# Merge, output projection and second norm as one pipeline, with the samples' RWKV step on TensorE inside it

## The chip, the cores and the metric

The kernel runs on all eight cores of one Trainium2 chip. Each core takes one prompt (2048 tokens) and four of the 32 samples (one token each); the cores exchange nothing. The metric is the device time of the slowest core in microseconds. Engine names: PE is TensorE (PEld its weight loads), DVE VectorE, ACT ScalarE, POOL GpSimd, SP SyncE, which here only issues DMAs.

## The reference, cut to what matters

One layer of a hybrid decoder: dilated window attention and RWKV-7 time mixing on the same normalised input, merged by sigmoid gates, an output projection, a residual, a second RMS norm, and a SwiGLU feed-forward (D_FF is 2816, 22 tiles of 128) with a final norm. D_MODEL is 1024, with 16 RWKV heads of 64.

```
def rwkv7_time_mix(p, prev, wkv0, lw):
...
    xm = pf + (shifted - pf) * lw['mu_shift']
    r, k, v, xw, xa, xg = split_cols(xm, [B_WIDTH] * 3 + [DECAY_LORA, AAA_LORA, GATE_LORA])
...
    def step(S, inp):
        r_t, w_t, k_t, v_t, kk_t, a_t = inp
        sa = jnp.einsum('bhij,bhj->bhi', S, -kk_t)
        S = (S * w_t[:, :, None, :] + sa[..., None] * (kk_t * a_t)[:, :, None, :]
             + v_t[..., None] * k_t[:, :, None, :])
        return S, jnp.einsum('bhij,bhj->bhi', S, r_t)
...
    out = (yn + bonus.reshape(Bn, T, B_WIDTH)) * gate
    return out, p[:, -1], S_last
...
    y_a = o_a @ lw['w_proj_a']
    y_b = o_b @ lw['w_proj_b']
    merged = jax.nn.sigmoid(gate_a.astype(jnp.float32)) * y_a + jax.nn.sigmoid(gate_b.astype(jnp.float32)) * y_b
    out = (merged @ lw['w_out']).astype(h.dtype)
...
def trunk_layer(x, pos, kv_bufs, shift_prev, wkv_prev, lw):
    mix, new_kv, shift_last, wkv_last = hybrid_mixer(rms_norm(x, lw['norm_mix']), pos, kv_bufs, shift_prev, wkv_prev, lw)
    x = x + mix
    hn = rms_norm(x, lw['norm_ffn'])
    ffn = (jax.nn.silu(hn @ lw['w_gate']) * (hn @ lw['w_up'])) @ lw['w_down']
    return x + ffn, new_kv, shift_last, wkv_last
```

## The kernel before, in words

Every engine runs a list written out by hand, in seven phases. After a phase each engine drains and waits until all five have reached the same point (`end_phase`, wait at L163). The phases, with T for 2048 tokens in NB = 16 tiles of 128 rows, and NS = 4 samples:

- A normalises the input and transposes it; B is the attention, for the samples too; D is the RWKV of the prompt, a loop over t = 0 to 40 whose last rounds only drain it. B's last DMA on SP's queue writes the samples' attention columns, `oaS`, to HBM (L454), and SP waits for it to land before the phase ends. At D's end POOL starts the loads of E1's weights `Wpa`, `Wpb` and `Wg` (L1037 to L1040).
- E1 is the merge. Chunks of 512 tokens (four, and then a fifth of the four samples), and in a chunk eight groups, one for each 128 of the 1024 channels. A group is 28 matmuls (L1912) into four PSUM results: gate a and gate b from `hc1` (8 matmuls each), `y_a` from `qc1` (4), `y_b` from `oc1` (8). ACT takes two sigmoids (L1925), DVE two products (L1937) and a sum (L1939) into `mT`. SP loads the chunks of `hc1`, `qc1` and `oc1` from HBM (L1888), the first two right at the start of the phase.
- After each group stands a slice of the samples' RWKV step (`X_tensor`, `X_scalar`, `X_vector`): transposes of `shs` and `praw`, fp32 matmuls (L1701) for the low-rank parts, the gate and sums over a head, and the state step itself on DVE. For that step the five vectors of a sample go to HBM and come back spread over the partitions in `bcx` (L1689). The step's result `osb` goes to HBM (L1694), and the fifth chunk is loaded from there.
- E2 goes over 17 row tiles (the last has the 4 samples): 16 matmuls of the output projection (L1984), the residual on DVE (L2003, two halves), the sum of squares on ACT (L197), mean on DVE, square root on ACT, reciprocal and scaling on DVE (L220), 8 transposes on PE (L234) and a copy by ACT into `hF`. The residual rows go to HBM for later.
- E3 is the feed-forward's first half: 22 tiles f, and for each the five chunks (512, 512, 512, 512, 4 columns) with 8 matmuls for gate and 8 for up (L2045). E4 is its second half: 17 row tiles of 44 matmuls (L2084), residual, final norm as in E2, and the store of y; the tile of 4 rows comes last.

## Time and profile before

The profiled execution took 2735.65 us; the two timed runs shown have a median of 2735.19 (2723.33 to 2747.05). The trace is that of the slowest core, whose first to last instruction spans 2733.9 us; the other cores' spans lie between 2703.9 and 2733.9. Times within the trace count from the span's start.

| stretch of the slowest core | from | to | us |
|---|---|---|---|
| end of D to E1's first matmul | 1833.8 | 1858.3 | 24.5 |
| E1, four chunks of the prompt | 1858.3 | 2116.3 | 258.0 |
| E1, to the end of the samples' chunk | 2116.3 | 2148.2 | 31.9 |
| E2 | 2148.2 | 2249.7 | 101.5 |
| E3 | 2249.7 | 2564.8 | 315.1 |
| E4, PE's part | 2565.8 | 2727.4 | 161.6 |

PE is busy for 82% of the span, DVE 50%, ACT 38%, POOL 15%. An operation's row gives start, duration, engine, line, result <- operands and how many instructions it merges; in brackets stands the idle time of the engine just before and who ended it. A fp32 matmul shows as two instructions.

### The profile page before, as it was taken

What the parts mean: (1) busy time and instruction counts of PE and PEld (TensorE: products, weight loads), DVE (VectorE), ACT (ScalarE), POOL (GpSimd) and SP (SyncE); (2) the same over time, 40 slices, a digit from 0 to 9 for tenths busy, and PEclk for the clock granted to TensorE, in tenths of its full rate; (3) what the DMA queues carried; (4) which work ended last, traced back from release to release, by engine and by line L of the source; (5) the groups of instructions that cost most, each with busy time, mean ns of one, the idle gap of its engine ahead of it and who ended that gap; (6) DMA issues with size and microseconds to landing.
All of it is one profiled execution on the core that took longest, in us unless ns stands there. A gap on an engine that the chain in (4) does not pass through costs nothing.

```text
span 2733.9 us, 62203 instructions; the slowest of 8 cores (2703.9 to 2733.9 us)
## 1 busy us (share of the span) xinstructions
PE 2232.5 (82%) x23657; PEld 1230.2 (45%) x23657; DVE 1360.6 (50%) x2352; ACT 1039.3 (38%) x2373; POOL 421.2 (15%) x592
## 2 busy tenths in 40 slices
PE   2899998784678877788888887756898579999999
PEld 1554544331245554455555555523444234444443
DVE  3666657673466666566777665422244242111233
ACT  5565665442234544354555443401111241111111
POOL 0343233332111111111111111000010001111000
PEclk9999999886778898899999887858899799999999
DMA  8825127632100025320000007112131754554232
GB/s 204 202 89 134 44 65 115 91 49 26 52 17 18 4 22 29 15 35 21 8 22 8 6 6 88 33 40 66 40 98 35 155 167 58 58 59 56 46 108 93
DMA packets 153074, 169.88 MB, mean 62 GB/s; under 512 B 77580, under 2 KB 123052, under 8 KB 151752
## 3 DMA queue, kind: packets, MB, share of 16 engines
q1 hardware_dynamic: 66048, 114.99, 15.8%
q0 software_dynamic: 86736, 50.92, 15.7%
q8 instruction: 196, 3.21, 0.5%
q14 instruction: 94, 0.77, 0.1%
HBM read 160.59 MB, written 48.57 MB: 77 GB/s over the span
## 4 chain that ended last, share of the span: by engine, by line
PE 53%; DVE 15%; issue 12%; ACT 9%; DMA 7%; POOL 2%; DVEq 1%; SPq 1%; another core or an unknown queue 0%; ACTq 0%; POOLq 0%
PE ps L1074 20%; PE ps L2045 12%; PE ps L2084 6%; PE ps L1912 5%; PE ps L477 4%; ACT t_tmix L1376 2%; DVE t_G L1479 2%; DVE t_nr L750 2%; ACT t_Pq L639 2%; PE ps L1984 1%; DMA t_oc<-obT_scr 1%; DMA t_bcx<-xr_scr 1%; POOL t_kb L707 1%; DMA t_Axst<-x 1%; DVE t_NW L1629 1%
## 5 line engine op out<-in xcount | busy, mean ns | idle before, releaser
L1074 PE MATMUL ps<-t_hc,t_Wr 128*128 128x512 bf16 (+1 forms) x960 | 251.7, 413 | 60.1 <-DMA t_bo<-bo 33.7
L477 PE MATMUL ps<-t_W,t_hT 128*128 128x512 bf16 x768 | 191.8, 400 | 8.7 <-ACT t_Vr L675 4.1
L2061 DVE TENSOR_TENSOR t_actT<-t_sgl,ps 128x512 bf16<-128x512 f32 (+1 forms) x110 | 62.1, 580 | 254.8 <-PE ps L2045 254.4
L1912 PE MATMUL ps<-t_hc,t_Wg 128*128 128x512 bf16 (+1 forms) x640 | 135.6, 365 | 64.3 <-DMA t_oc<-obT_scr 53.7
L1376 ACT ACTIVATE t_tmix<-ps,t_mu_c 128x512 f32<-128x512 f32 (+1 forms) x120 | 82.6, 688 | 273.4 <-PE ps L1074 197.8
L1074 PEld LDWEIGHTS ps<-t_hc,t_Wr 128*128 128x128 bf16 (+1 forms) x960 | 95.1, 106 | 182.0 <-issue 104.6
L2045 PE MATMUL ps<-t_hF,t_WG 128*128 128x512 bf16 (+1 forms) x880 | 175.5, 338 | 0.6 <-ACTq L163 0.6
L2045 PE MATMUL ps<-t_hF,t_WU 128*128 128x512 bf16 (+1 forms) x880 | 174.6, 337 | 0.0
L1074 PE MATMUL ps<-t_NW,t_Lt 64*64 64x128 bf16 (+1 forms) x2560 | 103.0, 226 | 82.8 <-DVE t_NW L1629 32.4
L639 ACT ACTIVATE t_Pq<-ps,t_nm 128x256 bf16<-128x256 f32 (+1 forms) x384 | 158.6, 442 | 16.8 <-DVE t_mx L758 9.4
L2084 PE MATMUL ps<-t_Wd,t_actT 128*128 128x512 bf16 (+1 forms) x748 | 161.7, 379 | 0.8 <-DVEq L163 0.8
L2054 ACT ACTIVATE t_sgl<-ps 128x512 f32<-128x512 f32 (+1 forms) x110 | 56.4, 512 | 254.1 <-PE ps L2045 254.1
L648 ACT COPY t_Pk<-ps 128x1024 bf16<-128x1024 bf16 (+1 forms) x96 | 82.3, 857 | 185.0 <-PE ps L526 178.4
L1074 PEld LDWEIGHTS ps<-t_NW,t_Lt 64*64 64x64 bf16 x2560 | 81.3, 119 | 128.2 <-issue 127.4
L1472 ACT CAST t_NW<-ps 128x512 bf16<-128x512 f32 x128 | 75.5, 590 | 152.0 <-PE ps L1074 151.9
L477 PEld LDWEIGHTS ps<-t_W,t_hT 128*128 128x128 bf16 x768 | 91.2, 125 | 79.8 <-issue 25.1
L1912 PEld LDWEIGHTS ps<-t_hc,t_Wg 128*128 128x128 bf16 x640 | 57.5, 106 | 136.0 <-issue 88.3
L1629 DVE TENSOR_TENSOR t_NW<-ps,t_NW 128x512 bf16<-128x512 f32 x128 | 87.7, 685 | 57.2 <-ACT t_NW L1472 38.4
L2045 PEld LDWEIGHTS ps<-t_hF,t_WG 128*128 128x128 bf16 x880 | 75.1, 98 | 84.7 <-issue 2.3
L2045 PEld LDWEIGHTS ps<-t_hF,t_WU 128*128 128x128 bf16 x880 | 75.1, 98 | 84.0 <-issue 1.6
L2084 PEld LDWEIGHTS ps<-t_Wd,t_actT 128*128 128x128 bf16 (+1 forms) x748 | 72.5, 97 | 89.6 <-issue 1.3
L1013 POOL COPY t_carry<-t_tmix 128x1 f32<-128x1 f32 (+1 forms) x120 | 21.9, 183 | 585.9 <-ACT t_tmix L1376 583.3
(362 smaller groups left out, 4617.0 us busy)
## 6 DMA issues: line engine op xcount, KB each, us to landing
t_hc<-hT_scr SPq DMA_DIRECT2D x12, 1024.0 KB, 8.2
kv_p<-t_kv SPq DMA_DIRECT2D x21, 512.0 KB, 2.6
num_scr<-t_nr SPq DMA_DIRECT2D x32, 264.0 KB, 2.8
...
```

The source lines that it names most:

```text
L477: ins = pe.matmul(pb[M1_ if j == 1 else M0_], lhsT=hT[:, kc, tok0:tok0 + d * 127 + 1:d], rhs=W3[k % 2][j][:, kc, :], start=(kc == 0), stop ...
L639: ins = a.activation(out=Pq[u][:, hh, c0:256], in_=pb[4 + 2 * u + hh % 2][:, hh // 2 * 256 + c0:hh // 2 * 256 + 256], func=AF.Exp, scale=0 ...
L648: a.copy(out=Pk[u][:, :, k0:2, :], in_=pbh[T0_].rearrange("p (h k q) -> p h k q", h=4, k=2)[:, :, k0:2, :]).then_inc(*BA.by("PT", b, u))
L1074: return pe.matmul(out, lhsT=lhsT, rhs=rhs, start=start, stop=stop, skip_group_check=True)
L1376: a.activation(out=tmix[i % 2][0:wide(lt), 1:513], in_=pb[bk][0:wide(lt), :], func=AF.Identity, scale=mu_c[0:wide(lt), ct:ct + 1]).then_in ...
L1472: a.copy(out=NW[:, :, 0, :], in_=S01[:, :, 0, :]).then_inc(*DA.by("N", p, k))
L1629: v.tensor_tensor(out=dst, in0=S01[:, :, 1, :], in1=NW[:, :, 1, :], op=ALU.add).then_inc(*DV.by("W", p, k))
L1912: ins = pe.matmul(pb[k % 6][:, 0:n_], lhsT=W[:, kc, c0:c0 + 128], rhs=src[s_][:, kc, 0:n_], start=(kc == 0), stop=(kc == nk - 1), skip_gro ...
L2045: ins = pe.matmul(pb[2 * (i % 2) + j][:, 0:n_], lhsT=W[f % 2][:, kc, :], rhs=hF[:, kc, hc0:hc0 + n_], start=(kc == 0), stop=(kc == 7), ski ...
L2054: a.activation(out=sgl[i % 2][:, 0:n_], in_=pb[2 * (i % 2)][:, 0:n_], func=AF.Silu).then_inc(*FA.by("silu", i))
L2061: v.tensor_tensor(out=actT[:, i // 5, oc0:oc0 + n_], in0=sgl[i % 2][:, 0:n_], in1=pb[2 * (i % 2) + 1][:, 0:n_], op=ALU.mult).then_inc(*FV. ...
L2084: ins = pe.matmul(pb[2 * (i % 2) + hf][0:nrow(i), :], lhsT=actT[:, f, i * 128:i * 128 + nrow(i)], rhs=Wd[:, f, hf * 512:(hf + 1) * 512], s ...
```

## The change

E1 to E4 become one phase E without barriers; the barrier after D stays.

- The four prompt chunks run as before, but the four results of a group have one PSUM bank each (0 to 3) in place of six that rotate. From the second chunk on, every second group is followed on PE by the 16 matmuls of `out_proj` for a tile of the chunk before, and by the transposes of the tile before that. DVE, ACT and POOL do the residual, the squares, the root and the scaling of these tiles between their parts of the groups. After the fourth chunk come eight groups of 4 columns for the samples, with the last four tiles of 128 rows and the samples' tile between them; those are the drain of the pipeline.
- The samples' step moves into the eight groups of the first chunk, between the second and third result of a group (and after the first or fourth, for the low-rank parts and the gate). In place of rows sent through HBM, PE spreads v and reads the state with 16 matmuls of 64x64 each (`spread_v`, `state_read`), and 16 more give the output (`state_out`); DVE keeps five operations of 512 columns for a sample. The inputs come in the layout in which they are used, so the transposes of `shs` and `praw` go. `oaS` and `osb` stay in SBUF.
- In D, SP loads at t = 33 `ssT`, `bones`, the state `Sn` and the first `qc1`, at t = 36 the first `hc1` and `oc1`, each behind waits.
- Reciprocal roots become an addition and a power of -0.5 on POOL (`row_root`).
- The feed-forward's chunks have 411, 411, 410, 410 and 410 columns. In its second half the tile of 4 rows comes second, and the last tile has 128 rows.

The core of the diff, with functions in full only where they are new:

```diff
-            s.wait_ge(*BV.to("oaS"))
-            s.dma_start(out=qT_d[:, :, T:T + NS], in_=oaS[:]).then_inc(d_spill, 16)
...
+                if t == 33:
+                    s.wait_ge(*DP.to("y", 27))
+                    s.wait_ge(*DP.to("proj", NU - 1, 11))
+                    s.dma_start(out=ssT[:], in_=ssT_d).then_inc(d_xs[0], 16)
+                    s.dma_start(out=bones[:], in_=bones_d).then_inc(d_xs[1], 16)
+                    s.dma_start(out=Sn[:], in_=swkv_d).then_inc(d_xs[1], 16)
+                    s.dma_start(out=qc1[0][:], in_=qT_d[:, :, 0:512]).then_inc(d_in[0], 16)
+                if t == 36:
+                    s.wait_ge(*DP.to("BK", NU - 1))
+                    s.dma_start(out=hc1[0][:], in_=hT_d[:, :, 0:512]).then_inc(d_in[0], 16)
+                    for i in range(2):
+                        s.wait_ge(d_ob[i], 160)
+                    s.dma_start(out=oc1[0][:], in_=obT_d[:, :, 0:512]).then_inc(d_in[0], 16)
...
+            def spread_v(b):
+                for a_ in range(8):
+                    for hp in range(2):
+                        ins = mm(pb[PT_][half(hp), a_ * 64:(a_ + 1) * 64], xm[half(hp), 16 + a_, b:b + 1].broadcast_to([64, 64]), ident[half(hp), half(hp)])
+                ins.then_inc(*XP.by("v", b))
+            def state_read(b):
+                for a_ in range(8):
+                    for hp in range(2):
+                        ins = mm(pb[PO + b % 2][half(hp), a_ * 64:(a_ + 1) * 64], kkx[half(hp), a_, b:b + 1].broadcast_to([64, 64]), Sn[half(hp), b, a_, :])
+                ins.then_inc(*XP.by("sa", b))
+            def state_out(b):
+                pe.wait_ge(*XV.to("S", b))
+                for a_ in range(8):
+                    for hp in range(2):
+                        ins = mm(A_[half(hp), 160 + a_ * NS + b:161 + a_ * NS + b], Sn[half(hp), b, a_, :], xm[half(hp), a_, b:b + 1])
+                ins.then_inc(*XP.by("y", b))
...
+            if j == 1 and 2 <= i <= 4:
+                b = i - 1
+                state_read(b)
+                state_out(b - 1)
+                spread_v(b)
...
+                v.wait_ge(*XP.to("v", b))
+                tt_(tvk[:], pb[PT_].rearrange(p8, a=8), over64(k2x[:, :, b])).then_inc(*XV.by("vk", b))
+                v.wait_ge(*XP.to("sa", b))
+                tt_(tsa[:], pb[PO + b % 2].rearrange(p8, a=8), over64(bx[:, :, b])).then_inc(*XV.by("sab", b))
+                tt_(S_, S_, over64(wx[:, :, b])).then_inc(*XV.by("S0", b))
+                settled("S0", b)
+                tt_(S_, S_, tsa[:], ALU.add).then_inc(*XV.by("S1", b))
...
+        def row_root(p, n, i):
+            r = nrow(i)
+            p.wait_ge(*n.A.to("sq", i))
+            p.tensor_scalar(out=n.ss[0:r, 2 * i + 1:2 * i + 2], in0=n.ss[0:r, 2 * i:2 * i + 1], scalar1=1e-6, scalar2=None, op0=ALU.add).then_inc(*n.G.by("me", i))
+            p.wait_ge(*n.G.to("me", i))
+            p.tensor_tensor(out=n.ss[0:r, 2 * i + 1:2 * i + 2], in0=n.ss[0:r, 2 * i + 1:2 * i + 2], in1=mhalf[0:r, 0:1], op=ALU.pow).then_inc(*n.G.by("rc", i))
...
+        def row_scale(v, n, i, bufs):
+            r = nrow(i)
+            v.wait_ge(*n.G.to("rc", i))
+            if i == n.first:
+                v.wait_ge(n.d_g, 16)
+            v.scalar_tensor_tensor(out=n.hb[bufs % 2][0:r, :], in0=n.x[bufs % 4][0:r, :], scalar=n.ss[0:r, 2 * i + 1:2 * i + 2], in1=n.g_bc[0:r, :],
+                                   op0=ALU.mult, op1=ALU.mult).then_inc(*n.V.by("hb", i))
...
+        def rows_T_pe(pe, i):
+            r = nrow(i)
+            pe.wait_ge(*nF.V.to("hb", i))
+            if i:
+                pe.wait_ge(*nF.A.to("hT", i - 1))
+            else:
+                pe.wait_ge(*XV.to("vk", 3))
+            for kc in range(8):
+                ins = pe.transpose(pbh[PT_][:, kc * 128:kc * 128 + r], nF.hb[i % 2][0:r, kc * 128:(kc + 1) * 128], identb[0:r, 0:r])
+            ins.then_inc(*nF.P.by("T", i))
...
+        def out_proj(pe, i):
+            ch, n_ = i // 4, nrow(i)
+            if i == 0:
+                pe.wait_ge(*XV.to("os"))
+                pe.wait_ge(d_e2, 32)
+            if i == NB:
+                pe.wait_ge(*EV.to("smerge", 7))
+            elif i % 4 == 0:
+                pe.wait_ge(*EV.to("merge", ch * 8 + 7))
+            for hf in range(2):
+                if i:
+                    pe.wait_ge(*nF.V.to("res", i - 1, hf))
+                for kc in range(8):
+                    src = mT[ch % 2][:, kc, i % 4 * 128:i % 4 * 128 + 128] if i < NB else mTs[:, kc, :]
+                    ins = pe.matmul(pb[PO + hf][0:n_, :], lhsT=src, rhs=Wout[:, kc, hf * 512:(hf + 1) * 512], start=(kc == 0), stop=(kc == 7), skip_group_check=True)
+                ins.then_inc(*nF.P.by("proj", i, hf))
...
+        def gated(pe, key, i, m, n_, srcs, before_):
+            for j, (W, c0, src, nk) in enumerate(((Wg, m * 128, srcs[0], 8), (Wg, 1024 + m * 128, srcs[0], 8), (Wpa, m * 128, srcs[1], 4), (Wpb, m * 128, srcs[2], 8))):
+                if before_ is not None:
+                    sgk, gk, bi = before_
+                    pe.wait_ge(*(EA.to(sgk, bi, j) if j < 2 else EV.to(gk, bi, j - 2)))
+                for kc in range(nk):
+                    ins = pe.matmul(pb[j][:, 0:n_], lhsT=W[:, kc, c0:c0 + 128], rhs=src[:, kc, 0:n_], start=(kc == 0), stop=(kc == nk - 1), skip_group_check=True)
+                ins.then_inc(*EP.by(key, i, j))
+                if key == "m" and i < 8:
+                    X_tensor(pe, i, j)
...
+        def fchunk(c):
+            return (411, 411 * c) if c < 2 else (410, 822 + 410 * (c - 2))
...
+        def E_tensor(pe):
+            pe.wait_ge(d_xs[1], 16 * 2)
+            for ch in range(4):
+                pe.wait_ge(d_in[ch % 2], 48 * (ch // 2 + 1))
+                if ch == 0:
+                    pe.wait_ge(d_e1, 128)
+                for m in range(8):
+                    i = ch * 8 + m
+                    gated(pe, "m", i, m, 512, (hc1[ch % 2], qc1[ch % 2], oc1[ch % 2]), ("sg", "g", i - 1) if i else None)
+                    if ch and m % 2:
+                        b = (ch - 1) * 4 + m // 2
+                        out_proj(pe, b)
+                        if b:
+                            rows_T_pe(pe, b - 1)
+            pe.wait_ge(*XV.to("os"))
+            for m in range(8):
+                gated(pe, "s", m, m, NS, (hxs, oaS, osb), ("ssg", "sgm", m - 1) if m else ("sg", "g", 31))
+                if m % 2:
+                    b = 12 + m // 2
+                    out_proj(pe, b)
+                    rows_T_pe(pe, b - 1)
+            out_proj(pe, NB)
+            rows_T_pe(pe, NB - 1)
...
+        def E_vector(v):
+            X_vector(v, -1, False)
+            for i in range(32):
+                ch, m = divmod(i, 8)
+                u = i % 2
+                b = (ch - 1) * 4 + m // 2
+                if i < 8:
+                    X_vector(v, i, False)
+                for j, t_ in enumerate((sga[u], sgb[u])):
+                    v.wait_ge(*EA.to("sg", i, j))
+                    v.wait_ge(*EP.to("m", i, 2 + j))
+                    v.tensor_tensor(out=t_[:], in0=t_[:], in1=pb[2 + j], op=ALU.mult).then_inc(*EV.by("g", i, j))
+                    if j == 0 and ch and b >= 1:
+                        if m % 2 == 0:
+                            scale_rows(v, b - 1)
+                v.wait_ge(*EV.to("g", i, 1))
+                if ch >= 2 and m == 0:
+                    v.wait_ge(*nF.P.to("proj", (ch - 2) * 4 + 3, 1))
+                v.tensor_tensor(out=mT[ch % 2][:, m, :], in0=sga[u][:], in1=sgb[u][:], op=ALU.add).then_inc(*EV.by("merge", i))
+                if i < 8:
+                    X_vector(v, i, True)
+                if ch and m % 2:
+                    row_add(v, nF, b, b, PO)
...
+            for m in range(8):
+                u = m % 2
+                for j, t_ in enumerate((sga[u], sgb[u])):
+                    v.wait_ge(*EA.to("ssg", m, j))
+                    v.wait_ge(*EP.to("s", m, 2 + j))
+                    v.tensor_tensor(out=t_[:, 0:NS], in0=t_[:, 0:NS], in1=pb[2 + j][:, 0:NS], op=ALU.mult).then_inc(*EV.by("sgm", m, j))
+                v.wait_ge(*EV.to("sgm", m, 1))
+                v.tensor_tensor(out=mTs[:, m, :], in0=sga[u][:, 0:NS], in1=sgb[u][:, 0:NS], op=ALU.add).then_inc(*EV.by("smerge", m))
+                if m == 0:
+                    scale_rows(v, 11)
+                if m % 2:
+                    b = 12 + m // 2
+                    row_add(v, nF, b, b, PO)
+                    scale_rows(v, b)
+            row_add(v, nF, NB, NB, PO)
+            scale_rows(v, NB)
```

On SP, at the end of B and the start of D (`oaT_scr` takes the attention's columns, `hT_scr` holds the normalised input), before:

```order
L452 DMA t_nr<-num_scr 128x2x528
L443 DMA oaT_scr<-t_oaT 512x1x128 x4
L454 DMA oaT_scr<-t_oaS 512x1x4
L1047 DMA t_hc<-hT_scr 128x8x512
L1049 DMA t_mu_c<-mu_c 128x27
```

and now:

```order
L453 DMA t_nr<-num_scr 128x2x528
L444 DMA oaT_scr<-t_oaT 512x1x128 x4
L1046 DMA t_hc<-hT_scr 128x8x512
L1048 DMA t_mu_c<-mu_c 128x27
L1048 DMA t_cols<-cols 128x40
```

The store of the samples' columns is gone from the queue, and nothing takes its place.

On PE, in the first chunk of the merge (`t_hc` with `t_Wg` are the gates, `t_qc` and `t_oc` the two projections), before, around a slice of the samples' step:

```order
L1912 MATMUL ps<-t_hc,t_Wg 128x512 x16
L1912 MATMUL ps<-t_qc,t_actT 128x512 x4
L1912 MATMUL ps<-t_oc,t_actT 128x512 x8
L1716 MATMUL ps<-t_ident,t_praw 8x128 x4
L1912 MATMUL ps<-t_hc,t_Wg 128x512 x16
```

and now, in group 3, where the state of a sample is read, the last one's output taken and the next one's v spread:

```order
L1938 MATMUL ps<-t_hc_62,t_Wg 128x512 x16
L1713 MATMUL ps<-t_Sn,t_kkx 64x64 x16
L1713 MATMUL ps<-t_xm,t_Sn 64x1 x16
L1713 MATMUL ps<-t_ident,t_xm 64x64 x16
L1938 MATMUL ps<-t_qc_64,t_Wpa 128x512 x4
L1938 MATMUL ps<-t_oc_66,t_Wpb 128x512 x8
```

The slice of four transposes between groups becomes 48 small fp32 matmuls inside a group.

On PE, at the end of E2 and the start of the feed-forward (`t_actT` holds the merged rows, `t_Rhb` the normalised ones), before:

```order
L1984 MATMUL ps<-t_actT 128x512 x16
L234 MATMUL ps<-t_identb,t_Rhb 128x128 x8
L1984 MATMUL ps<-t_actT 4x512 x16
L234 MATMUL ps<-t_identb,t_Rhb 128x128 x8
L234 MATMUL ps<-t_identb,t_Rhb 128x4 x8
L2045 MATMUL ps<-t_hF,t_WG 128x512 x8
```

and now, from the samples' last group on (`t_Wr` holds the samples' operands):

```order
L1938 MATMUL ps<-t_Wr,t_Wg 128x4 x16
L1938 MATMUL ps<-t_Wr,t_Wpa 128x4 x4
L1938 MATMUL ps<-t_Wr,t_Wpb 128x4 x8
L1929 MATMUL ps<-t_Wout,t_mT 128x512 x16
L1907 MATMUL ps<-t_identb,t_Rhb 128x128 x8
L1929 MATMUL ps<-t_Wout,t_mTs 4x512 x16
L1907 MATMUL ps<-t_identb,t_Rhb 128x128 x8
L2073 MATMUL ps<-t_hF,t_WG 128x411 x8
L2073 MATMUL ps<-t_hF,t_WU 128x411 x8
L1907 MATMUL ps<-t_identb,t_Rhb 128x4 x8
```

The samples' groups stand between the last tiles, and the feed-forward's first chunk starts ahead of the last tile's transposes.

## Rows read from the trace of the kernel before

**Rows 1.** Stretches: us, busy (count) PE, PEld, DVE, ACT, POOL; granted clock, DMA, GB/s.
```profile
1833.80:1858.30 24.50, 0.00 (x0) 0.00 (x0) 0.00 (x0) 0.00 (x0) 2.81 (x3) 0.50 0.91 199
1858.30:2116.30 258.00, 228.17 (x1030) 106.90 (x1030) 97.66 (x169) 45.65 (x76) 15.52 (x25) 0.93 0.20 52
2116.30:2148.20 31.90, 6.49 (x226) 6.26 (x226) 5.20 (x26) 2.67 (x16) 1.78 (x2) 0.58 0.51 68
2148.20:2249.70 101.50, 73.66 (x409) 34.25 (x410) 47.67 (x85) 37.22 (x69) 3.52 (x4) 0.94 0.65 182
2249.70:2564.80 315.10, 315.10 (x1758) 147.02 (x1759) 61.44 (x109) 57.48 (x110) 47.50 (x62) 0.99 0.47 57
2565.80:2727.40 161.60, 161.60 (x748) 72.41 (x748) 48.20 (x81) 22.91 (x49) 0.00 (x0) 1.00 0.28 98
```

**Rows 2.** Chain that ended last, E1 and E2: start, us, what.
```profile
1984.68 6.06 PE ps L1912 x28
...
2108.28 16.07 DMA obT_scr<-t_osb
2125.67 14.47 DMA t_oc<-obT_scr
...
2176.05 3.47 PE ps L1984 x16
...
2180.32 1.29 DVE t_Rxst L2003 x2
...
2184.33 1.30 DVE t_Rhb L220
2186.47 3.47 PE ps L1984 x16
```

**Rows 3.** SP in order of time at B's end, and line L454's landing.
```profile
661.35 0.58 SPq L454 DMA_DIRECT2D oaT_scr<-t_oaS  x1
...
DMA to landing us min/median/max: 20.2/20.2/20.2
```

**Rows 4.** PE in order of time, in E1's first chunk and a half.
```profile
1912.78 0.60 PE L1716 MATMUL ps<-t_ident,t_praw 128*8 128x128 f32 x4 [2.33 <-DVE t_shs L1793]
1913.21 5.30 PE L1912 MATMUL ps<-t_hc,t_Wg 128*128 128x512 bf16 x16
...
1942.82 5.06 PE L1701 MATMUL ps<-t_xm,t_w2a 64*128 64x4 f32 x32 [2.09 <-DVE t_shs L1793]
1947.81 5.10 PE L1912 MATMUL ps<-t_hc,t_Wg 128*128 128x512 bf16 x16
...
1996.61 3.62 PE L1912 MATMUL ps<-t_hc,t_Wg 128*128 128x512 bf16 x16
```

**Rows 5.** PE in D, in order of time: fp32 matmuls with 64 weight columns.
```profile
1646.51 1.09 PE L1074 MATMUL ps<-t_ident,t_rstd 128*64 128x128 f32 x16
...
1657.88 1.97 PE L1074 MATMUL ps<-t_ident,t_dinv 128*64 128x128 f32 x16
```

**Rows 6.** E2's transposes on PE, in order of time.
```profile
2170.21 0.61 PE L234 MATMUL ps<-t_identb,t_Rhb 128*128 128x128 bf16 x8
```

**Rows 7.** POOL's lines L1013 and L1020: ns min/median/max.
```profile
L1013 POOL COPY t_carry<-t_tmix x120: 173/183/186, 698.2 to 1646.8; 128x1 f32<-128x1 f32 x112, 32x1 f32<-32x1 f32 x8
...
L1020 POOL TENSOR_TENSOR t_AR<-t_rr,t_gam x32: 1169/1176/1545, 707.8 to 1654.2; 128x512 bf16<-128x512 f32 x32
```

**Rows 8.** PE's waits from 1664 to 1766 us, E1's weights loading: total, times, longest.
```profile
PE ps L1074 <- issue: 15.0, 6, 3.7
```

**Rows 9.** PE in E3, in order of time.
```profile
2561.01 1.89 PE L2045 MATMUL ps<-t_hF,t_WG 128*128 128x512 bf16 x8
2562.73 1.89 PE L2045 MATMUL ps<-t_hF,t_WU 128*128 128x512 bf16 x8
```

**Rows 10.** The end, in order of time, and landing of y's stores (line L2073).
```profile
2727.59 0.67 DVE L2003 TENSOR_TENSOR t_Yxst<-t_Yxst,ps 4x512 f32<-4x512 f32 x1 [4.07 <-PE ps L2084]
...
2731.87 0.28 SPq L2073 DMA_DIRECT2D ys<-t_Yhb  x1
...
DMA to landing us min/median/max: 2.7/2.9/3.0
```

More of the change, by code:

```diff
@@ new lines, in build @@
+        nF.first, nF.before = 0, {i_: i_ - 1 for i_ in range(1, NB + 1)}
+        def rows_T_pe(pe, i):
+            r = nrow(i)
+            pe.wait_ge(*nF.V.to("hb", i))
[6 more added lines that the diff above has]
+            ins.then_inc(*nF.P.by("T", i))
@@ L2005, in E2_vector @@
[L2005 to L2015 removed]
+            s.wait_ge(*nF.V.to("hb", NB))
+            s.dma_start(out=nY.g_bc[:], in_=norm_final_d.partition_broadcast(128)).then_inc(nY.d_g, 16)
@@ new lines, in E_sync, with store_y @@
+            s.wait_ge(*nF.P.to("T", NB))
+            for q in range(4):
+                load_x1(s, q)
+            for q in range(NB + 1):
+                store_y(s, q)
+                if q + 4 <= NB:
+                    load_x1(s, q + 4)
+            s.wait_ge(nY.d_o[0], 16 * 9)
+            s.wait_ge(nY.d_o[1], 16 * 8)
+        order4 = [0, NB] + list(range(1, NB))
+        nY.first, nY.before = 0, {order4[q_]: order4[q_ - 1] for q_ in range(1, NB + 1)}
+        def store_y(s, q):
+            k = order4[q]
+            dst = y_d[k * 128:(k + 1) * 128, :] if k < NB else ys_d
+            s.wait_ge(*nY.V.to("hb", k))
+            s.dma_start(out=dst, in_=nY.hb[q % 2][0:nrow(k), :]).then_inc(nY.d_o[q % 2], 16)
@@ L2049, in E3_scalar @@
             for i in range(110):
-                n_ = chunk(i % 5)[0]
+                n_ = fchunk(i % 5)[0]
                 a.wait_ge(*FP.to("g", i))
```

670 lines of the change are left out of this document (284 added, 386 removed).

## The prediction, made before the changed kernel ran

> **What bounds the kernel now.** I read the stretches of the slowest core from D's end on [rows 1], then the chain of waits [rows 2], then engines in order of time. E3 and E4 are bound by PE: busy for the whole 315.1 and 161.6 us at a granted clock of 0.99 and 1.00, the 2.4 GHz level. E1 and E2 are not. Before E1's first matmul all compute engines stand still for 24.5 us, waiting for the first chunk's inputs. In the 258.0 us of its four prompt chunks PE is busy for 228.2; the pure groups would take 32 x 6.06 = 194 us [rows 2]. The 31.9 us behind them hold 6.5 us of PE: the samples' result is stored (16.07 us) and the fifth chunk loaded (14.47 us) one after the other [rows 2]. E2 takes 101.5 us for 73.7 of PE, and its tiles follow each other at 10.42 us (2186.47 less 2176.05), for 3.47 us of projection: adds, squares, root and scaling lie on the chain. So from 1833.8 to 2249.7, 415.9 us, PE waits much, and DVE (busy 151 us) and ACT (86) have room [rows 1]. One more place lies far ahead: at B's end SP stores `oaS` at 661.35, and that store of 4 KB lands 20.2 us later [rows 3], at 681.55; all five engines wait for it.
>
> **The change part by part.** The profiled execution, 2735.65 us, is the base; it is within 0.5 us of the median.
>
> B's end: the store of `oaS` goes. The store of the last prompt tile stands just ahead of it on the queue, issued by 661.35; with y's landing as the nearest price, 2.7 to 3.0 us [rows 10], the phase ends at 664.3 instead of 681.6. **-17 us** (ends -15 and -18).
>
> D: the loads at t = 33 and 36 stand on SP behind waits for matmuls of rounds 32 to 35, which are done when SP comes to them, since it has just waited for results of those rounds; the stores of `ob` queued behind them, which DVE waits for two rounds later, lose about a microsecond of issue. But the loads (some 3.5 MB) run beside D's last rounds. While the 14 MB of E1's weights loaded, PE lost 15.0 us in six gaps that no semaphore explains [rows 8]; 3.5 parts of 14 are 3.8 us. **+3** (0 to +7).
>
> E's start: the first inputs lie in SBUF, the weights landed in D. 24.5 us become about 0.5.
>
> First chunk: eight groups of 6.06 are 48.5 us. Into them go the samples' matmuls, all on PE's path. The low-rank parts cost 5.06 us as before [rows 4], the gate has as many instructions, 5.06 again, and four small sums two each at the same 158 ns, 1.3: 11.4 us. New are twelve sets of 16 fp32 matmuls on 64x64 (32 instructions each). The trace has none of them. Nearest is D's fp32 matmul with 64 weight columns: 16 instructions in 1.09 us, 68 ns each, or 1.97 for as many at the low level of the clock [rows 5]; its moving side has 128 columns, here 64 or 1. Bounds: half of 68 ns, 1.1 us a set; 158 ns, as for 128 weight columns [rows 4], 5 us a set. I take 2.2, by the nearest row: 26 us. Behind such stretches matmuls run partly at the low level: the 16 after the low-rank parts took 5.10 us, those after a 2.33 us gap 5.30, against 3.62 at the high one [rows 4]. About 2 us in each of eight groups is 16 (8 to 30). PE also waits for DVE: the state of a sample is ready some 5.5 us after a group's last matmul (product, sum and five operations, 0.65 each by [rows 2], with gaps), and PE asks for the output after two results and a read, 3.46 + 2.2; only the fourth sample has no read ahead of it and costs 2 us. The load of the second chunk and of `Wout` beside it may cost PE another 2 [rows 8]. Sum: 48.5 + 11.4 + 26 + 16 + 2 + 2 = 106 us (80 to 150).
>
> The Trainium skill (TensorEngine Tiling (Array Packing), section Performance Considerations) gives each matmul about 60 cycles, so that one moving column costs as much as 60; by this the four sets with one column would cost 32 x 25 ns = 0.8 us as an estimate, and the sum would be 5.6 us lower. No row here shows such a set.
>
> Chunks two to four: 24 x 6.06 = 145.4; twelve projections of 3.47, 41.6; eleven transposes of 0.61 [rows 6], 6.7. Sum 194. What it hides: in two groups with a projection and transposes (16.2 us) DVE has six operations, two adds and a scaling, 0.65 x 6 + 1.29 + 1.30 = 6.5 us [rows 2], ACT about 5 (45.65 / 32 for a group, 37.22 / 17 for a tile [rows 1]). The scaling stands on DVE between the group's two products and waits for squares and root: the next group's fourth result would wait if the two POOL operations took over 4.7 us (from a projection's end: transposes 0.6, a result 1.7, its sigmoid 0.6 and squares 1.2 make 4.1; then root, scaling 1.3, product 0.7; PE needs the bank at about 11). A column copy on POOL takes 0.18, an operation over 512 columns 1.18 [rows 7]; I take 0.8 for addition and power with the hops between. Chunk 3's and 4's inputs wait on SP behind stores of the residual, but are asked for eight groups ahead, 64 us, which hides a load; without that cover each would cost up to the 24.5 us of E1's start [rows 1].
>
> Drain: the samples' groups need DVE and ACT, which stand behind the scaling of the tile just projected. From a projection's end: half an add and the squares 2.1, root 0.8, scaling 1.3, the group's products and transposes about 1.5, the next projection 3.5: some 9.5 us a tile, hardly better than E2's 10.42. The twelfth tile's group and the 13th's projection take 6.5, three tiles 28.5, the last one's chain and transposes 6.5: 41.5 us (38 to 47).
>
> E1 and E2 together: 0.5 + 106 + 194 + 41.5 = 342 against 415.9. **-74**.
>
> Feed-forward: now 14.32 us for each f (315.1 / 22). 512 columns take 215 ns (8 in 1.72) [rows 9], 213.3 of them for the columns themselves at 2.4 GHz; so 410.4 columns take about 173, and 80 x 173 = 13.86. 22 x 0.46 is **-10** (0 if short matmuls keep more overhead). The weights' loads have the same 14 us a tile as before. The seam to E4, 0.8 us without the barrier: **-1**. E4 stays at PE's 161.6: a tile has 9.5 us for DVE's 2.6 and the root.
>
> The end: add, squares, root, scaling take as long for 128 rows as for 4, from 2727.59 to the store at 2731.87, and the store lands at most 3.0 us later instead of about 2 [rows 10]: **+1**.
>
> Sum: -17 + 3 - 74 - 10 - 1 + 1 = -98; 2735.65 less 98 is **2638 us**. Two per cent, about what a measurement of this kernel can tell from no change, is 55.
>
> **The rivals.** (1) Slower than before: the power on POOL is slow. No row shows one; the cheap copy of a column [rows 7] speaks against it. If addition and power take p, each of eleven pairs of groups pays p - 4.7, each of five tiles of the drain p - 0.8, and each of 17 tiles of E4 p - 5.1 (4.4 + p against 9.5): 33p - 142. The gain is gone at p = 7.3 us, and from 9.0 the kernel is slower by over 2%; at p = 10 it takes 2638 + 188 = 2826.
>
> The Trainium skill (GPSIMD Engine Reference, section 2.1, Instruction dispatch) has the first call of a freshly loaded routine pay a load of some 6 us. Here that would meet the samples' root, once, where DVE may lose 5 us before PE notices and the first projection comes two groups later: by this rule the sum would be a microsecond higher. No run here shows such a load.
>
> (2) The first chunk is bound by the samples' step: sets at 5 us, more of the time at the low clock; 34 + 11 more, 2683 us. For it: D mixes small and large matmuls, and the matmuls behind gaps and small fp32 stretches in E1 are slow [rows 4]. Against it: the row with 64 weight columns [rows 5].
>
> (3) The overlap doesn't come about: the tiles' chain holds up the groups, and each of twelve tiles still adds 10.4 us instead of 4.1: 76 more, 2714. Against it: DVE's 6.5 us in 16.2, and waits that have one group's room.
>
> (4) The second feed-forward chunk starts at column 411, two bytes off a multiple of four; E3's chunks so far start at multiples of 512. If PE read these at half speed, 22 x 16 x 173 ns are 61 us: 2699. Nothing in the trace speaks for it.
>
> **How the numbers follow.** The forecast has 0.77; its terms' ends reach from 2611 (sets at 1.1 us, little time at the low clock, D for nothing) to 2672. Rival 2 has 0.12, half of it under the 2% line of 2680; rival 3 0.05, rival 4 0.03, rival 1 0.03. Range 2611 to 2685: it leaves out rivals 1, 3, 4 and the outer parts of the others. Faster: 0.77 + 0.06 = 0.83; within 2%: 0.06 + 0.05 + 0.03 = 0.14; slower 0.03.
>
> **What would show each step.** B's end and D's start 17 us closer. First matmul within a microsecond of D's end. First chunk about 106 us, with sets of 2.2 us and groups behind them at the low clock. Pairs of groups at 16.2 us with the clock at 1.00. Tiles of the drain at about 9.5 us, ended by DVE's scaling. Feed-forward 305 us. What would make it wrong: an unseen price of the power, or of 64x64 fp32 sets; and D's last rounds, if the loads disturb PE more than in proportion.

## The result, and the profile after

The changed kernel takes 2564.33 us (median of 11 runs) against 2736.31 (10 runs beside it); the ratio is 0.939, interval 0.935 to 0.943. The forecast was 2638, range 2611 to 2685: the direction holds, the size does not; 74 us came on top. (Some medians below hold runs on a disturbed die; ratios and stages leave those out.)

The profiled execution took 2563.05 us; core 4 is slowest with a span of 2561.5. Its stretches answer to [rows 1]: E's start, the first chunk, chunks two to four, the drain (which here runs on to the last tile's transposes, 5.4 us into the feed-forward), the feed-forward, its second half.

```profile
1755.40:1755.90 0.50, 0.03 (x1) 0.06 (x2) 0.32 (x2) 0.00 (x0) 0.10 (x1) 0.50 0.00 0
1755.90:1842.80 86.90, 82.99 (x683) 48.98 (x684) 31.36 (x63) 14.24 (x25) 1.76 (x2) 0.86 0.31 75
1842.80:2034.60 191.80, 191.14 (x957) 89.24 (x954) 79.82 (x115) 50.17 (x80) 17.91 (x28) 1.00 0.38 102
2034.60:2087.20 52.60, 37.50 (x370) 19.84 (x367) 18.36 (x42) 15.74 (x36) 4.67 (x12) 0.81 0.20 72
2087.20:2391.90 304.70, 304.70 (x1743) 169.30 (x1743) 62.88 (x108) 56.04 (x110) 47.40 (x62) 0.99 0.49 61
2391.90:2553.50 161.60, 161.60 (x750) 72.45 (x748) 43.77 (x50) 18.39 (x32) 12.47 (x32) 1.00 0.28 92
```

The merge pipeline does what it should: PE is busy for 191.14 of 191.80 us of chunks two to four. But E begins at 1755.4 us and not, as forecast, near 1820 (1833.8 less 14): most of the miss lies ahead of E, in B and D, where the edit moves little. To see where, I took three marks on every core: the issue of D's first load of `hc`, E's first load, and the first matmul of the feed-forward. Means over eight cores, us:

```
                        D begins   length of D   E to feed-forward
before                    679.4       1142.8          413.1
after                     638.7       1107.2          324.5
```

B's last third ran differently, though its code is the same but for the store at its end. Here are the windows 440 to 480 and 480 to 520 us of core 5 (columns as in [rows 1]), of the kernel before:

```profile
440.00:480.00 40.00, 29.48 (x218) 14.10 (x215) 31.83 (x59) 22.34 (x65) 15.51 (x11) 0.95 0.70 58
480.00:520.00 40.00, 30.89 (x189) 13.88 (x189) 24.83 (x42) 16.47 (x45) 12.37 (x9) 0.79 0.55 76
```

and of the changed one:

```profile
440.00:480.00 40.00, 32.84 (x254) 16.00 (x254) 35.92 (x63) 22.99 (x66) 18.57 (x13) 1.00 0.23 65
480.00:520.00 40.00, 33.94 (x249) 16.21 (x247) 33.19 (x58) 23.74 (x67) 17.19 (x13) 0.96 0.43 132
```

Read the last two columns: before, the DMA engines are busy for 0.70 of their time to move 58 GB/s, after for 0.23 to move 65. The stores of `oaT`, which begin at about 450 us, are the only transfers of that stretch that differ between the kernels, and only in two lines which the diff above leaves out:

```
-    qT_d = nc.dram_tensor("oaT_scr", [128, 4, T + NS], BF16, ...)
+    qT_d = nc.dram_tensor("oaT_scr", [128, 4, T], BF16, ...)
-    obT_d = nc.dram_tensor("obT_scr", [128, 8, T + NS], BF16, ...)
+    obT_d = nc.dram_tensor("obT_scr", [128, 8, T], BF16, ...)
```

The samples' columns moved to SBUF, so a row of these scratch tensors shrank from 2052 elements (4104 bytes) to 2048 (4096). Counted from the tensor's start, row r began 8r bytes past a multiple of 64, and every stored piece with it ("odd rows" below).

D shows it in PE's waits that no semaphore explains (total, times, longest; core 5). Before:

```profile
PE ps L1074 <- issue: 43.4, 12, 9.6
```

After:

```profile
PE ps L1086 <- issue: 6.6, 7, 2.2
```

Core 5 shows it most. On the mean of the cores these waits fall from 31.0 to 10.5 us. PE's busy time in D falls too, from 925.7 to 912.9 us for the same matmuls, with a granted clock of 0.86 and then 0.88. Together that is 33 of D's 35.6 us.

### The profile page after: what moved, and what is told of

The parts are those of the page before. It is cut to its first block, busy times and chain, and to the rows that moved or that the text cites. A ratio compares the mean times of both kernels' runs of the same rounds, so it can differ in the third digit from the quotient of the medians.

```text
span 2561.5 us, 62676 instructions; the slowest of 8 cores (2536.7 to 2561.5 us)
## 1 busy us (share of the span) xinstructions
PE 2212.4 (86%) x23979; PEld 1258.0 (49%) x23979; DVE 1332.3 (52%) x2256; ACT 1025.5 (40%) x2334; POOL 436.9 (17%) x635
## 4 chain that ended last, share of the span: by engine, by line
PE 58%; DVE 16%; issue 11%; ACT 9%; DMA 3%; POOL 2%; DVEq 1%; ACTq 0%; SPq 0%; POOLq 0%
PE ps L1086 21%; PE ps L2073 12%; PE ps L1938 7%; PE ps L2088 6%; PE ps L476 4%; DVE t_nr L749 3%; PE ps L1929 2%; ACT t_tmix L1388 2%; DVE t_G L1491 2%; POOL t_kb L706 1%; ACT t_Pq L638 1%; DMA t_Axst<-x 1%; DVE t_NW L1641 1%; ACT t_NW L1484 1%; PE ps L1713 1%
## 5 line engine op out<-in xcount | busy, mean ns | idle before, releaser
L1086 PE MATMUL ps<-t_hc,t_Wr 128*128 128x512 bf16 (+1 forms) x960 | 245.3, 405 | 34.1 <-DVE t_xh L1527 15.6
L2182 DVE TENSOR_TENSOR t_actT<-t_sgl,ps 128x410 bf16<-128x410 f32 (+1 forms) x110 | 64.0, 582 | 242.4 <-PE ps L2073 242.4
L2073 PE MATMUL ps<-t_hF,t_WU 128*128 128x410 bf16 (+1 forms) x880 | 172.2, 338 | 0.0
L2073 PE MATMUL ps<-t_hF,t_WG 128*128 128x410 bf16 (+1 forms) x880 | 171.4, 337 | 0.0
L2127 ACT ACTIVATE t_sgl<-ps 128x410 f32<-128x410 f32 (+1 forms) x110 | 56.4, 512 | 248.2 <-PE ps L2073 248.2
L1938 PE MATMUL ps<-t_hc,t_Wg 128*128 128x512 bf16 x512 | 122.0, 393 | 3.3 <-SPq L161 3.3
L2073 PEld LDWEIGHTS ps<-t_hF,t_WU 128*128 128x128 bf16 x880 | 85.7, 97 | 68.7 <-issue 1.6
L2073 PEld LDWEIGHTS ps<-t_hF,t_WG 128*128 128x128 bf16 x880 | 85.3, 97 | 67.7 <-issue 0.2
L1487 ACT CAST t_Lt<-ps 128x512 bf16<-128x512 f32 x160 | 95.4, 596 | 33.9 <-PE ps L1086 33.9
```

Source lines behind the costliest of these rows:

```text
L1086: return pe.matmul(out, lhsT=lhsT, rhs=rhs, start=start, stop=stop, skip_group_check=True)
L1487: a.copy(out=Lt[:].rearrange("p g t -> p (g t)"), in_=S2[:, :]).then_inc(*DA.by("L", p, k))
L1938: ins = pe.matmul(pb[j][:, 0:n_], lhsT=W[:, kc, c0:c0 + 128], rhs=src[:, kc, 0:n_], start=(kc == 0), stop=(kc == nk - 1), skip_group_check ...
L2073: ins = pe.matmul(pb[2 * (i % 2) + j][:, 0:n_], lhsT=W[f % 2][:, kc, :], rhs=hF[:, kc, hc0:hc0 + n_], start=(kc == 0), stop=(kc == 7), ski ...
```

## The experiments

**Even rows in the kernel before, odd rows in the changed one.** Four kernels, on why B and D became shorter; theory 1 is the rows, theory 2 everything else of the edit.

```
e1 -  oaT_scr [128, 4, T + NS], obT_scr [128, 8, T + NS]   (before)
   +  oaT_scr [128, 4, 2304],   obT_scr [128, 8, 2304]
e2 -  oaT_scr [128, 4, T],      obT_scr [128, 8, T]        (after)
   +  oaT_scr [128, 4, T + NS], obT_scr [128, 8, T + NS]
e3    as e2, obT_scr alone                                 (after)
e4 -  hT_scr [128, 8, HTW]                                 (after)
   +  hT_scr [128, 8, 2304][:, :, 0:HTW]
```

> The kernel before with one thing changed: the rows of the two scratch tensors oaT and obT are 2304 elements (4608 bytes) apart instead of T+NS = 2052 (4104 bytes), so that no stored piece begins 8, 16, 24 ... bytes off. Theory 1 (the pitch: stores to rows 4104 bytes apart are slow, hold the DMA engines, and with them the loads of B's last third and of D): the last oaT store of B is issued about 25 us earlier (near 636 instead of 661), the DMA share of 440 to 560 us falls from 0.6 to 0.7 to under 0.3, D takes about 1105 us instead of 1141 to 1152, and the time is 2670 us (2650 to 2690). Theory 2 (B and D became shorter through what is in the code: the store of the samples' columns that is gone from B's end, other places of the tiles, scratch tensors that no longer exist): the pitch does nothing, 2735 us (2715 to 2745), B's last store near 661, D near 1150.

> The changed kernel with the old row pitch T+NS for oaT and obT and nothing else put back. Theory 1 (the pitch): 2628 us (2605 to 2650), the DMA share of 440 to 560 us is 0.6 or more again, B's last oaT store near 660, D near 1145. Theory 2 (something else of the change): 2564 us (2550 to 2575), with D's start near 637 and D near 1101 to 1111.

> The changed kernel with the old pitch T+NS for obT alone, which only D writes; oaT keeps its even rows. Theory 1: B stays as in the changed kernel (D's start at 634 to 644), D takes 1140 to 1150 us instead of 1096 to 1117, and the time is 2600 us (2590 to 2620). If D's loss in the kernel before did not come from the obT stores but from how late B hands over (its loads pressed together), D stays near 1101 and the time near 2564. Theory 2: 2564.

> The changed kernel with the pitch of the third scratch tensor, hT, evened as well (2304 elements instead of 2056, which is 4112 bytes): it is written once, as one run of 32 KB per partition, and read in 1 KB pieces (landing of a 1 MB load 6.1 us). If pieces that begin off the even places are slow to read as well as to write, these loads land in 4 to 5 us, and at the loads that PE waits for (D's start, each 512 columns) some us come off: 2550 to 2560 us. If only writing is slow, the time stays: 2564 us (2555 to 2572), and storing hT as eight runs of 4 KB per partition costs nothing.

Measured, stages as above:

```
                        D begins   D       E       time   ratio to before
before                    679.4   1142.8   413.1   2736
e1 before, even rows      637.2   1104.7   392.1   2644   0.967 (0.961 to 0.972)
e2 after, odd rows        665.1   1119.9   324.9   2611   0.956 (0.951 to 0.962)
e3 after, odd obT         640.8   1115.1   323.0   2577   0.943 (0.939 to 0.947)
after                     638.7   1107.2   324.5   2564   0.939 (0.935 to 0.943)
e4 after, even hT too     641.5   1104.5   323.9   2567   0.941 (0.936 to 0.945)
```

Theory 2 falls: two shapes in the kernel before, with not one instruction changed, give 91 us, more than theory 1 asked (2644 against 2650 to 2690), since the old merge gains 21 as well. And the two small stores whose landings I had counted on, that of `oaS` (20.2 us, [rows 3]) and of `osb` (16.07, [rows 2]), are quick as soon as the rows are even. Line L454 and then L1694 in e1, core 5:

```profile
DMA to landing us min/median/max: 3.0/3.0/3.0
...
DMA to landing us min/median/max: 2.8/2.8/2.8
```

So these were not prices of small stores as such. Reading rows 16 bytes apart from even ones costs nothing that e4 can show.

But theory 1 does not close: odd rows cost D 38 us in the kernel before and 13 in the changed one, and odd `obT` alone 8. In e2 the time was as forecast and D was not (1145); e3's 2577 lies between its two theories. Hence the next.

**Odd rows of one tensor, and where they lie.**

```
e5  -  oaT_scr [128, 4, T + NS]                 (before)
    +  oaT_scr [128, 4, 2304]
e11    xr_scr declared behind obT_scr, not ahead of it (before)
e13 -  num_scr [2, T, 528]                      (e2)
    +  num_scr [2 * T * 528 + 20480], cut back to the same view
e14    the same line                            (after)
```

> The kernel before with even rows (2304 elements) for oaT alone; obT keeps the pitch T+NS. With both even, D took 1105 us on the mean of the cores and the time was 2644; with both odd 1143 and 2736. Theory 1a (D's 38 us come from D's own stores to obT): B ends as with both even (D's start near 637), D stays near 1140 and the merge and projection stretch near 405, so 2690 us (2675 to 2705). Theory 1b (most of D's loss comes with the odd rows of oaT, as in the changed kernel, where the odd obT alone cost D only 8 us): D 1110 to 1120 and 2665 us (2650 to 2675).

> The kernel before, odd rows kept, with the declaration of the samples' small scratch tensor xr moved behind obT, as a look at why the same odd rows cost D 38 us in the kernel before and 13 in the changed one (means over the cores). Theory A (where obT begins in memory decides how its stores fare; xr is gone in the changed kernel and obT moved up by its 80 KB): D falls from 1143 to about 1118 and the run to about 2710 us. Theory B (the place does not matter; the stores hold the DMA engines as before, and how many of PE's fetches of instructions fall into those stretches differs with the program): D stays at 1135 to 1150 us on the mean of the cores and the run at 2725 to 2745 us.

> The changed kernel with the old pitch T+NS for oaT and obT (that took 2611 us, D 1120 on the mean of the cores) and the scratch tensor num declared 80 KB longer than it is used, so that what is declared behind it, obT among them, begins 80 KB later, as in the kernel before. Theory A (with odd rows it matters where obT begins; the converse of moving it up by 80 KB in the kernel before, where D fell from 1143 to 1115): D goes up to 1138 to 1145 and the time to 2635 us (2625 to 2650). Theory B (D's fall in that one look had another cause): D stays at 1115 to 1125 and the time at 2611 us (2600 to 2620).

> The changed kernel, even rows as it has them, with num declared 80 KB longer in the same way. Theory A has the place matter for odd rows alone, so D stays at 1107 and the time at 2564 us (2555 to 2573). If the place matters by itself, whatever the rows, D goes up here as well, by 10 us or more, and the time to 2575 or more.

```
                            D begins   D       E       time   ratio to before
e5 before, odd obT            641.6   1129.2   415.2   2689   0.975 (0.971 to 0.979)
e11 before, obT 80 KB up      670.2   1115.2   403.4   2692   single run; before 2743
e2 after, odd rows            665.1   1119.9   324.9   2611   0.956 (0.951 to 0.962)
e13 e2, behind num 80 KB on   676.6   1162.9   323.6   2654   0.965 (0.957 to 0.974)
e14 after, even, moved        640.1   1108.2   323.8   2567   0.933 (0.925 to 0.941)
```

e5 meets theory 1a's time, 2690, but by another split: B is given back, D lies between the two forecasts, and E is where it was (the old merge pays for odd `obT`, not `oaT`). As the rows of `oaT` grow, `obT` also begins 252 KB later in e5, so its D is not the price of odd `obT` at the old place. e11 and e13 go theory A's way from either side, and further than I had put it: a move of 80 KB takes 28 us from D with odd rows or adds 43, and does nothing with even ones. The cores do not overlap: D takes 1108 to 1127 us in e11 and 1130 to 1152 before, 1149 to 1180 in e13 and 1113 to 1127 in e2. The ratios of e2 and e13 touch, so their difference rests on D. (D's beginning differs by 9 and 12 us as well, but with odd rows the cores of one run differ by more: 652 to 684 us in e11.) If the scratch tensors lie in the order of their declaration, that would be the rest of D's gain in the changed kernel too: `xr` went, and `obT` lies 80 KB earlier. Whether the tensor that counts is `obT` alone, these edits cannot say (e11 also moves `xr`, e13 `sq`).

One store shows how it happens. On core 0, three microseconds from a store of `obT` with nothing beside it, then fourteen from three loads of `w_in` with a store of `obT` among them; the last two columns are DMA share and GB/s. Before:

```profile
985.90:988.90 3.00, 2.63 (x79) 2.26 (x77) 2.54 (x5) 0.69 (x3) 0.00 (x0) 0.55 0.13 44
1054.70:1068.70 14.00, 10.76 (x232) 7.37 (x226) 6.92 (x12) 6.86 (x15) 3.27 (x5) 0.88 1.32 68
```

After:

```profile
926.50:929.50 3.00, 3.00 (x94) 2.67 (x90) 2.71 (x6) 1.09 (x4) 0.00 (x0) 0.69 0.13 44
987.10:1001.10 14.00, 10.89 (x241) 7.50 (x236) 7.10 (x13) 6.53 (x14) 3.46 (x5) 0.88 0.64 68
```

The same stretch with loads in e2, in e13 and in e11:

```profile
1030.50:1044.50 14.00, 7.44 (x195) 5.84 (x189) 6.62 (x11) 5.31 (x9) 3.33 (x5) 0.91 1.18 67
```
```profile
1038.00:1052.00 14.00, 8.30 (x194) 6.05 (x190) 6.93 (x12) 6.09 (x13) 3.29 (x5) 0.92 1.50 68
```
```profile
1012.70:1026.70 14.00, 11.12 (x234) 7.60 (x230) 7.07 (x13) 7.13 (x15) 2.65 (x6) 0.88 0.70 68
```

The bytes are the same in all. Alone, an odd store takes the engines no longer than an even one (0.13). Beside loads the share doubles (1.32, 1.18 and 1.50 against 0.64; a packet, one piece of a transfer, counts with its whole time where it begins, so a share can pass 1), and it hardly rises in e11, where the odd rows lie in a kinder place. But it is not the store's packets that are slow. In the same 14 us, the queue of the `w_in` loads (`q0`) and that of the store (`q1`): packets, MB, share of the 16 engines. Before:

```profile
q0 software_dynamic: 3120, 0.79, 127.9%
q1 hardware_dynamic: 144, 0.13, 2.8%
```

After:

```profile
q0 software_dynamic: 3120, 0.79, 59.7%
q1 hardware_dynamic: 144, 0.13, 2.8%
```

The store takes 2.8% either way; the loads beside it take twice as long. Over the whole of D, on the mean of the cores, a 256-byte packet of these loads takes 43 ns after and in e1, 54 in e11, 57 in e2, 76 before and 79 in e13. That is the order of D's lengths: 1107 and 1105, then 1115, 1120, 1143 and 1163 us.

What PE then waits for the trace does not name: its "issue" waits in D are 43.4 us before and 55.8 in e13 against 6.6 after (core 5). Instructions come over the same DMA engines (a queue of their own, 196 packets before), and the longest such packet of a core in D took 4.6 us before, 4.8 in e13 and 1.8 after, on the mean of the cores. So late instructions would fit; that is argued, not shown. Why the place matters stays open.

**How even is even?** The changed kernel with rows of 4160 and of 4128 bytes:

```
-  oaT_scr [128, 4, T],    obT_scr [128, 8, T]
+  oaT_scr [128, 4, 2080], obT_scr [128, 8, 2080]     (e12: 2064)
```

> The changed kernel with rows of oaT and obT 2080 elements (4160 bytes) apart: every piece begins at a multiple of 64 bytes, most not at one of 128 or more. If it is the 8-byte offset that makes the stores slow, 64 bytes are even enough: landing of an oaT store 2.3 us, of an obT store 1.7, time 2564 us (2555 to 2575). If pieces must begin at larger steps, landings go up and the time lies between 2575 and 2611, where the old pitch stood.

> The changed kernel with rows of oaT and obT 2064 elements (4128 bytes) apart: every second row begins 32 bytes off a multiple of 64. With 64-byte places everything stood as with full rows (oaT store landing in 2.3 us, DMA share 0.27 from 440 to 560 us), with 8-byte places it was slow (share 0.65). If 32 bytes are even enough: share under 0.3 and a run of 2555 to 2575 us. If a store needs whole 64-byte places: half the rows are slow, share 0.4 to 0.5, and 2580 to 2600 us.

Both are as good as full rows: 2571 us, ratio 0.934 (0.931 to 0.938), and 2560 in a single run; D takes 1106.6 in both. B's window 440 to 480 of core 5, in e2 (8 bytes), e6 (64) and e12 (32):

```profile
440.00:480.00 40.00, 29.54 (x218) 13.96 (x216) 31.41 (x57) 22.32 (x66) 15.51 (x11) 0.93 0.67 58
```
```profile
440.00:480.00 40.00, 33.32 (x239) 15.91 (x238) 34.55 (x59) 22.84 (x66) 17.54 (x12) 0.91 0.21 63
```
```profile
440.00:480.00 40.00, 32.87 (x253) 16.12 (x254) 35.50 (x64) 23.54 (x69) 17.90 (x13) 0.96 0.23 65
```

So places of 64 bytes are enough, by e12's single run those of 32 too; places of 8 are not, and 16 was not tried for stores. The Trainium skill (Collectives: The Full Stack, section Rules for kernel authors) asks for collectives' buffers to be aligned to 32 bytes, so that the hardware need not read, modify and write. The shares of 0.23 at 32 bytes and 0.67 at 8 agree with that step; that a read stands behind the slow stores no run here shows.

**The feed-forward's chunks.**

```
-  return (411, 411 * c) if c < 2 else (410, 822 + 410 * (c - 2))
+  return (512, 512 * c) if c < 4 else (NS, T)
```

> The changed kernel with the old FFN chunks, four of 512 columns and one of 4, in place of five of 410 or 411. The FFN stretch took 308.5 to 310.2 us with even chunks and 315.4 to 316.4 in the kernel before, so if the chunks are what made it shorter: 316 us again, and 2571 us (2568 to 2576). If the shorter FFN comes from elsewhere (the clock, where the tiles lie, no gap at the seam to the second half), it stays near 309 and the time at 2564.

The feed-forward took 314.7 us (mean of the cores) against 309.4 after and 315.8 before, the seam included: the chunks are worth 5.3 us, and about one more is the seam that the barrier held. The ratio is 0.937 (0.934 to 0.940); the median, 2581, is higher than foreseen, on a chip where the kernel before took 2748.5.

**The drain and the samples' root.**

```
ACT, in the loop over the samples' groups m
-                if m == 0:
-                    sq_after(a, 11)
-                if m % 2:
-                    b = 12 + m // 2
-                    rows_T_act(a, b - 1)
-                    sq_after(a, b)
+                if m % 2 == 0:
+                    sq_after(a, 11 + m // 2)
+                else:
+                    rows_T_act(a, 11 + m // 2)
+            sq_after(a, NB - 1)
...
DVE, in the same loop
-                if m == 0:
-                    scale_rows(v, 11)
-                if m % 2:
+                if m % 2 == 0:
+                    scale_rows(v, 11 + m // 2)
+                else:
...
-                    scale_rows(v, b)
+            scale_rows(v, NB - 1)
...
DVE, the samples' steps behind the power; X_vector(v, i, True) now also runs for i = 8
+            if (i, late) == (8, True):
                 v.wait_ge(*XG.to("rstd"))
```

> The changed kernel with its end of the merge pipeline written in another order on ACT and VectorE, and the samples' root taken off the path. In the drain, ACT's squares and VectorE's scaling of a block now stand behind the samples' next group instead of ahead of it, as they do in the main loop; the samples' steps after the POOL power stand behind the merge of group 8 instead of ahead of its gating. Theory A (the drain's 10.5 to 12 us per pair are mostly a chain of one block's squares, root and scaling that PE waits out, and the stall of some 6 us near 1845 is VectorE waiting for the POOL power of 5.47 us): the drain falls from 52 to about 38 us, the stall goes, 2544 us (2536 to 2554). Theory B (the drain is bound by PE at a low clock, the matmuls of one projection taking 4.7 to 6.3 us there against 3.45 in the loop, and the stall is hidden elsewhere): 2560 us (2555 to 2568).

The chain of the changed kernel in the drain, core 4, from one projection to the next (start, us, what; the samples' group, then the next projection):

```profile
2042.32 0.45 PE ps L1907 x8
2042.77 0.50 PE ps L1938 x20
2043.39 0.35 issue
2043.77 1.16 ACT t_Rjunk L1873 x2
...
2045.45 0.57 POOL t_Rss L1880
...
2046.41 0.90 issue
...
2047.61 0.48 PE ps L1938 x12
2048.08 4.74 PE ps L1929 x16
```

The "issue" at 2046.41 is VectorE's scaling, which the chain does not name. In order of time, the scaling and PE's wait:

```profile
2046.11 1.28 DVE L1887 SCALAR_TENSOR_TENSOR t_Rhb<-t_Rx,t_Rss,t_Rg_bc 128x1024 bf16<-128x1024 f32 x1 [2.99 <-POOL t_Rss L1880]
2047.61 0.25 PE L1938 MATMUL ps<-t_Wr,t_Wpa 128*128 128x4 bf16 x4 [1.94 <-DVE t_sgb L2167]
```

Between two projections PE waits for ACT's squares, POOL's root and VectorE's scaling of the tile just projected, though its next work is the samples' group, which needs none of them. In the reordered kernel (core 0):

```profile
2041.33 0.93 PE ps L1939 x28
2042.34 3.40 PE ps L1930 x15
...
2047.51 0.85 PE ps L1939 x28
2048.43 3.40 PE ps L1930 x15
```

A tile now takes 6.2 us (2047.51 less 2041.33). The drain's granted clock on this core is 0.91, where it was 0.83, so the slow matmuls of theory B came at least in part with the waits. From the last matmul of the fourth chunk to the feed-forward, the mean of the cores falls from 50.2 to 37.0 us: theory A for the drain. For the root it falls: up to the first projection the mean goes from 98.7 to 97.4 us. While VectorE waited for the power, from 1844.75 on, PE went on with group 8 and the gates of group 9, and stood still for 0.66 us only. Over all the ratio is 0.930 (0.927 to 0.933), which times 2736 is 2545, theory A's time; the median on this chip is 2563. Beside it stands 0.934 (0.931 to 0.938) of e6 on the same chip, which is the changed kernel with other even rows. These intervals touch, so the gain rests on the stages: E is 14.6 us shorter than after, the feed-forward 1.0 longer. By them this is the fastest version here.

## Why the prediction missed

Terms, forecast and measured (means of eight cores; E's parts on core 4):

```
B's end          -17    -40.7   of which -14.3 with odd rows kept (e2)
D                 +3    -35.6   +2.5 with even rows in both (e1 to after)
E1 and E2        -74    -88.6   -67.6 with even rows in both
feed-forward     -11     -6.5   with the seam
end               +1     +1.5   8.0 us from the last matmul to the span's end, 6.5 before
```

The steps that failed are B's end (-17, ends -15 and -18) and D (+3, 0 to +7): the sum priced only the instructions that the edit moves there, and not the two shapes. They carry 62 of the 74 us, and what was missing in the sum is the price of odd rows: in e1 even rows alone take 42 us from the time up to D and 38 from D. The signs stood in my own rows: the 20.2 us landing of 4 KB [rows 3] and the 16.07 of 8 KB [rows 2], against 2.9 for the 512 KB stores of y [rows 10]. I took them as what small stores cost and never asked why. With odd rows the store that goes is worth 14.3 (e2), near the -17; with even rows it is worth nothing, D beginning at 637.2 with it (e1) and 638.7 without.

Nor is the +3 for the loads in D's last rounds shown: by e1 it is +2.5, but the D of seven versions of the changed kernel with even rows lies between 1104.5 and 1108.2. Its price, the 15.0 us of [rows 8], was itself mostly one of odd rows. The same loads of weights in e1, core 5, 1590 to 1692 us (total, times, longest):

```profile
PE ps L1074 <- issue: 6.2, 3, 2.8
```

E1 and E2, on core 4, answering to [rows 2, 4, 5, 7]:
- Start: 0.5 us (0.5 forecast).
- First chunk: 87 us (99.3 up to the first projection, less two groups of 6.05), against 106. The term that was mis-sized is that of the 64x64 fp32 sets: they cost 1.1 to 1.2 us mostly, and not 2.2. Two samples' sets on PE, in order of time: the read, the output with one moving column, the spread.

```profile
1784.66 1.15 PE L1713 MATMUL ps<-t_Sn,t_kkx 64*64 64x64 f32 x32
1786.85 1.19 PE L1713 MATMUL ps<-t_xm,t_Sn 64*64 64x1 f32 x32 [1.04 <-DVE t_Sn L1788]
1787.84 2.02 PE L1713 MATMUL ps<-t_ident,t_xm 64*64 64x64 f32 x32
...
1798.32 1.10 PE L1713 MATMUL ps<-t_xm,t_Sn 64*64 64x1 f32 x32 [0.59 <-DVE t_Sn L1788]
1799.24 1.16 PE L1713 MATMUL ps<-t_ident,t_xm 64*64 64x64 f32 x32
```

  The twelve keep PE busy for 15 us, not 26; [rows 5] has twice the moving columns, and I had taken its price whole. The low-rank parts with the first of the small sums (6.65) and the gate (5.28) were about as forecast, and what the lower clock and the waits add is 11 us where 20 stood. With the read at 1.15 us, PE asks for the output earlier and waits for all four samples' states (1.04, 0.59, 0.60 and 1.67 us), not for the fourth alone.
- One moving column costs nearly what 64 cost: from start to start 0.92 us for a set (1798.32 to 1799.24), against 1.09 (1799.24 to the next matmul, at 1800.33). The Trainium skill (TensorEngine Tiling (Array Packing), section Performance Considerations) has a floor of about 60 cycles for each matmul; the rows agree that there is a floor, at 29 ns for each of the 32 instructions with one column, where that gives 25 as an estimate.
- Pairs of groups: 15.98 us (16.2), clock 1.00.
- Drain: 47 us up to the feed-forward's first matmul (41.5); its tiles take 10.5 to 12.1 us (9.5), by the chain above.

So E's 15 us beyond the forecast are the first chunk (19 less) and the pairs (2 less), against the drain (6 more). Of the 88.6 us, 21 are again odd rows: e1's old merge takes 392.1. That these were in the forecast is luck: the waits for the stores and loads that it removed held them.

The feed-forward gains 5.3 by its chunks, not 10: 309.4 us for 22 x 80 matmuls are 175.8 ns each, where 173 were taken. No sign of rival 4. Rival 1 does not appear: addition and power of a column take 0.22 and 0.57 us.

```profile
1844.29 0.30 POOL L2003 TENSOR_SCALAR t_kkx<-t_kkx 128x32 f32<-128x32 f32 x1 [86.54 <-DVE t_kkx L1855]
1844.75 5.46 POOL L2005 TENSOR_TENSOR t_kkx<-t_kkx,t_mhalf 128x32 f32<-128x32 f32 x1
1862.45 0.22 POOL L1878 TENSOR_SCALAR t_Rss<-t_Rss 128x1 f32<-128x1 f32 x1 [12.24 <-ACT t_Rjunk L1873]
1862.82 0.56 POOL L1880 TENSOR_TENSOR t_Rss<-t_Rss,t_mhalf 128x1 f32<-128x1 f32 x1
```

The first power, over 32 columns, took 5.46. The Trainium skill (GPSIMD Engine Reference, section 2.1, Instruction dispatch) has the first call of a freshly loaded routine pay a load of some 6 us; this call is the first and also the only one with 32 columns, so the runs cannot tell a load from a price for each column. Rivals 2 and 3 fall with the rows above.

What stays open: why odd stores slow the loads beside them, why their place in memory changes the price, and what exactly PE lacks while they are written.
